# First token tile of a decoder trunk: another order of its attention and of the start of its expert stream

## The chip, the cores and the metric

One core of a Trainium2 chip runs the whole program in one launch. The metric is the device time of one execution in microseconds (us). TensorE (PE in the profile) has two levels of clock, 1.2 and 2.4 GHz; the profile gives the granted clock as a share of the upper one.

## The reference

Two layers over 256 tokens of width 1024. Cut to what matters:

```python
for i in range(DEPTH):
    h = h + token_mixer(rms_norm(h), ...)   # 4 forgetting heads | 4 stick-breaking heads | 4 latent heads, then w_o
    h = h + peer_ffn(rms_norm(h), ...)      # below
    h = h + per_layer_embedding(h, p[i], ...)
return rms_norm(h)

def chunk(xc):                               # peer_ffn for 128 tokens
    q = (xc @ w_query).reshape(c, 8, 2, 64)
    scores = einsum('chpd,hpnd->chpn', q, sub_keys)           # 128 keys a half
    s1, i1 = top_k(scores[:, :, 0], 16); s2, i2 = top_k(scores[:, :, 1], 16)
    top_s, top_j = top_k(s1[..., :, None] + s2[..., None, :], 16)   # 16 of 256 pairs
    ids = ...                                                  # 8 heads x 16 rows of 16384 a token
    pre = einsum('chkd,cd->chk', expert_u[ids], xc)
    return einsum('chk,chkd->cd', softmax(top_s) * gelu(pre), expert_v[ids])
```

Each token picks 128 expert rows of 8 KB (u and v side by side); these gathered rows are most of the bytes that the program reads.

## The kernel before, in words

The 256 tokens are two tiles of 128 tokens; with two layers there are four steps s (0 to 3), two tiles a layer. A step has these parts: **front** (norm, transpose, product with `w_in`, slab by slab of 128 rows), **leave** (the low-rank "latent" columns are copied out, transposed and normalised, and the forget gates summed up), **rest** (the three attentions, the product with `w_out`, the query product), and **choose** (scores against the keys, top 16, expert numbers, gates). For step 0 choose has five chunks of one or two heads.

The chosen rows come in 512 gathers, 128 a step. Gather n fills slot n % 8 of the tile `ring` with one row for each token. POOL issues it once the step's expert numbers are there and the slot is free. DVE then makes the dot with the tokens (`experts` on DVE), ACT makes gelu, gate and a diagonal matrix (`experts` on ACT), PE multiplies the v half into the accumulator `acc` (`experts` on PE) and thereby frees the slot (`row_used`).

All this is ordered by hand: `walk` runs the same sequence of parts on each engine, and each call of `turn()` within a part sends some of the stream's rows between the part's instructions. How many is read from `window_turns`: the sum of the numbers so far, as a share of the window's sum, times 128. So window 0 streams the rows of step 0 while step 1 is prepared, and so on. PE stays two rows behind these numbers and ACT one.

Before window 0 nothing streams: front, leave, rest and choose(0, 0) of step 0 run alone, with a counter `ahead` in place of `turn`. The eight slabs of `w_in` lie in the eight slots of `ring` at that time, so a slot's first gather also waits until step 1 has used its slab (`slab_used`). Step 1's product with `w_in` is in two parts. Its first columns (queries and keys of two attentions, eight matmuls a slab, "the columns" below) go into `acc` and are made by PE under step 0's attention; ACT copies them out of `acc` (`copy_heads(1)`). Its other columns (three matmuls a slab) are made after choose(0, 0)'s key products, and give the slots free. In the kernel before they go into `acc` as well, and step 1's leave follows at once, ahead of `begin(0)`, which loads h into `acc` and opens the stream.

Of the kernel before, what the change touches and what calls it, by code (L numbers as in the profile page):

```python
# [55 lines left out]
HALF = ROPE // 2  # L56
TAIL_COLS = D // 4
# [43 lines left out]
HEAD = [0.7] * 6  # L101
# [20 lines left out]
class Shares:  # L122


    def __init__(self, stream, step):
        self.stream, self.step, self.turns, self.n = stream, step, window_turns(step), 0
        self.sent = stream.early if step else 0
# [13 lines left out]
class Stream:  # L141


    def __init__(self, body, behind=0, early=0):
        self.body, self.behind, self.early = body, behind, early
# [6 lines left out]
def walk(stream, parts):  # L152

    def nothing():
        pass

# [31 lines left out]
def trunk(nc, x, p_t, pos, gains, forget_b, ffn_g, final_g, w_in, w_latent, w_out, w_query, keys,  # L188
          rows, w_ple, w_gate, consts, out):
    with ExitStack() as ctx:  # L190
# [121 lines left out]
        def score(hp, s):  # L312
# [3 lines left out]
            if s == 0:  # L316
                b, col = ((0, 0), (1, 0), (0, 1), (0, 2), (1, 1), (1, 2), (0, 3), (0, 0))[hd]
# [50 lines left out]
        latent_copied = sem("latent_copied")  # L368
        rotated_ready = sem("rotated_ready")
# [63 lines left out]
        def front_banks(s):  # L433

            return [acc[:, 0, :], acc[:, 1, :], acc[:, 0, :], acc[:, 1, :]] if s == 1 else [b[:, :] for b in bank[2:6]]
# [114 lines left out]
        def _(pe):  # L550
# [29 lines left out]
            def begin(w):  # L580
# [4 lines left out]
                else:  # L585
                    next_of(heads_ready, 2)
# [88 lines left out]
            def ahead():  # L675
# [6 lines left out]
                first = {10: (0, 2), 12: (2, 3), 14: (3, 5), 16: (5, 8)}.get(n, (0, 0))  # L682
                if n == 10:
                    next_of(hT_ready, 2)
                for k in range(*first):
# [4 lines left out]
            def leave(s, turn):  # L690

                l, t = layer_tile(s)
                cum, turned_lat = leave_banks(s)
                turn()
                next_of(normed)
                for k in range(3):
                    last = pe.transpose(turned_lat[:, k * P:(k + 1) * P], lat[:, k * P:(k + 1) * P], ident)
                last.then_inc(latent_turned, 1)
                turn()
# [7 lines left out]
                last.then_inc(cum_ready, 1)  # L707
                turn()
# [8 lines left out]
            def project_out(s, k):  # L717
# [8 lines left out]
                for c in range(2):  # L726
# [4 lines left out]
                    if kept:  # L731
                        last.then_inc(out_half, 1)
                if not kept:
                    release(last)

            def query_group(g):

                heads = range(*CHUNKS[0][g])
                for k in range(KT // 2):
# [10 lines left out]
                last.then_inc(query_half, 1)  # L750

            def keys_group(g):

                next_of(query_ready)
                if g >= 2:
                    pe.wait_ge(scores_read, g - 1)
# [7 lines left out]
            def rest(s, turn):  # L764
                l, t = layer_tile(s)
                if s == 1:
                    next_of(lift_copied, 2)
                    pe.wait_ge(scores_read, len(CHUNKS[0]))
                else:
                    next_of(latT_ready)  # L770
                    next_of(cum_copied)
# [4 lines left out]
                for k in range(2):  # L776
                    pe.matmul(bank[2][:, 0:384], latT[:, k, :], w[:, k * 384:(k + 1) * 384], start=(k == 0), stop=(k == 1))
                for c in range(2):
# [3 lines left out]
                turn()  # L782
                head_scores(s, qTf, kTf, HD, True)
                turn()
                next_of(rotated_ready)
                next_of(latent_copied, 4)
# [4 lines left out]
                turn()  # L791
                next_of(peak_ready)
# [7 lines left out]
                turn()  # L800
                turn()
# [29 lines left out]
                if s == 0:  # L831
                    project_out(s, 1)
                turn()
                turn()
                next_of(normed)
                if s == 0:
                    for k in range(KT // 2, KT):
                        last = pe.transpose(bank[2][:, k % 4 * P:k % 4 * P + P], y[:, k * P:(k + 1) * P], ident)
                    last.then_inc(turned, 1)
                else:  # L840
# [12 lines left out]
                if s == 0:  # L853
# [5 lines left out]
                    next_of(heads_ready, 6)  # L859
                    for k in range(KT):  # L860
                        project(1, 1, k, ring[:, k, :], hT_next).then_inc(slab_used, 1)
# [38 lines left out]
            def choose(s, c, turn):  # L900
                for i in range(len(CHOOSE)):
                    if (s, c, i) == (0, 1, 0):
                        next_of(latT_ready)
                        next_of(cum_copied)
                        query_group(2)
                        keys_group(2)
                    if (s, c, i) == (0, 1, 4):
                        query_group(3)
                    if (s, c, i) == (0, 2, 0):
                        keys_group(3)  # L910
                    if (s, c, i) == (0, 2, 1):
                        query_group(4)
                    if (s, c, i) == (0, 2, 3):
                        keys_group(4)
                    if (s, c, i) == (0, 2, 4):
                        pe.wait_ge(pT_in[0], 16)
                        products(0, 0, weights(), bank[2:4]).then_inc(lift_made, 1)
                    if (s, c, i) == (0, 3, 3):
# [109 lines left out]
        def _(act):  # L1028
# [38 lines left out]
            def copy_heads(s):  # L1067
# [3 lines left out]
                for b, qT, kT in zip(front_banks(s), (qTf, qTs), (kTf, kTs)):  # L1071
# [10 lines left out]
            def ahead():  # L1082
# [6 lines left out]
                if n == 22:  # L1089
                    next_of(ahead_heads)  # L1090
                    copy_heads(1)
# [5 lines left out]
            def leave(s, turn):  # L1097
# [12 lines left out]
                act.activation(zf[:, 2, :], zf[:, 2, :], ACT.Ln, bias=1.0).then_inc(forget_ln, 1)  # L1110
# [743 lines left out]
```

## Time and profile before

| | us |
|---|---|
| median of 3 runs | 1545.66 |
| the three runs | 1541.93, 1545.66, 1546.18 |
| the profiled execution | 1542.88 |
| its span (first to last instruction) | 1541.1 |

The span is 1.8 us under the profiled execution's own time, and that execution is 2.78 us under the median. Engine rows give the start, the duration and what an engine had waited for; rows of stretches give each engine's busy time, PE's granted clock, the mean busy share of the 16 DMA engines, and the bytes that they moved.

### The profile page before, as it was taken

How to read it: one execution, taken by the hardware profiler on the slowest of the kernel's cores; microseconds unless marked ns; L12 is line 12 of the kernel's file. 1: busy time of each engine (PE TensorE's matmuls, PEld its weight loads, DVE VectorE, ACT ScalarE, POOL GpSimd, SP SyncE). 2: the span in 40 equal slices, each digit the busy share in tenths (PEclk: the TensorE clock that was granted, in tenths of full speed). 3: DMA queues.
4: the chain of work that ended last, by engine and by line, in shares of the span. 5: the costliest groups of instructions: out<-in, count | busy, mean ns of one | idle time of the engine just before them, and what ended most of it. 6: DMA issues, size and time to landing. Idle time of an engine off the chain costs nothing.

```text
span 1541.1 us, 18383 instructions
## 1 busy us (share of the span) xinstructions
PE 1140.1 (74%) x6396; PEld 446.9 (29%) x6396; DVE 1041.7 (68%) x2668; ACT 575.3 (37%) x1801; POOL 587.0 (38%) x516
## 2 busy tenths in 40 slices
PE   8987677796668865788657887699565877766776
PEld 6753123351113522334112343245011311111112
DVE  3489987679976245667998536757799564545455
ACT  0514466233334145423334325733234343333332
POOL 0023544445433233435544333343354353343330
PEclk9999888996669977789688997899577886666568
DMA  9189999999999999999999999999999999999994
GB/s 361 58 317 361 422 421 380 403 408 421 421 421 397 418 417 419 421 417 402 421 421 411 417 418 420 404 399 418 419 421 420 368 422 421 421 421 422 421 421 172
DMA packets 90253, 607.35 MB, mean 394 GB/s; under 512 B 9904, under 2 KB 10416, under 8 KB 24624
## 3 DMA queue, kind: packets, MB, share of 16 engines
q0 software_dynamic: 73728, 536.90, 84.6%
q1 hardware_dynamic: 16272, 69.02, 11.3%
q8 instruction: 50, 0.82, 0.2%
q10 hardware_dynamic: 160, 0.26, 0.1%
q14 instruction: 43, 0.35, 0.1%
HBM read 605.09 MB, written 1.05 MB: 393 GB/s over the span
## 4 chain that ended last, share of the span: by engine, by line
DMA 39%; PE 27%; DVE 22%; ACT 5%; issue 4%; POOL 2%; SPq 0%; POOLq 0%; ACTq 0%; DVEq 0%
DMA ring<-in_rows,ids 38%; DVE ring L1280 11%; PE acc L576 9%; PE bank L728 2%; PE bank L954 2%; PE bank L872 2%; POOL ring L543 2%; PE bank L609 2%; PE bank L644 1%; DVE wb L1580 1%; DVE top_i L1574 1%; DVE top_i L1589 1%; ACT diag L1044 1%; PE bank L614 1%; ACT act_w L1041 1%
## 5 line engine op out<-in xcount | busy, mean ns | idle before, releaser
L543 POOL DMA_INDIRECT ring<-in_rows,ids x512 | 586.8, 1146 | 917.5 <-PE acc L576 755.4
L576 PE MATMUL acc<-ring,diag 64*64 64x512 f32 x3968 | 681.3, 795 | 307.2 <-ACT diag L1044 305.2
L1280 DVE CUSTOM_DVE_ANT_0 ring<-ring,xc 128x1024 f32<-128x1024 f32 x504 | 608.7, 1224 | 384.2 <-DMA ring<-in_rows,ids 380.1
L1035 ACT ACTIVATE gel<-pre 128x1 f32<-128x1 f32 x512 | 103.4, 202 | 787.2 <-DVE pre L1280 773.3
L576 PEld LDWEIGHTS acc<-ring,diag 64*64 64x64 f32 x3968 | 138.1, 160 | 793.4 <-ACT diag L1044 691.5
L1044 ACT ACTIVATE diag<-cst,act_w 128x64 f32<-128x64 f32 x512 | 178.1, 348 | 16.7
L1041 ACT ACTIVATE act_w<-gate,gel 128x1 f32<-128x1 f32 x512 | 150.7, 294 | 16.7
L728 PE MATMUL bank<-wring,hT 128*128 128x512 f32 x96 | 46.0, 623 | 3.7 <-DVE hT L1322 2.9
L872 PE MATMUL bank<-hT,held 128*128 128x128 f32 x384 | 46.1, 278 | 2.0 <-DVE hT L1319 2.0
L872 PEld LDWEIGHTS bank<-hT,held 128*128 128x128 f32 x384 | 43.8, 192 | 11.9 <-issue 7.3
L1280 DVE DVE_READ_ACCUMULATOR2_ANT pre<- 128x1 f32 x512 | 41.9, 82 | 0.0
L954 PE MATMUL bank<-wring,hT 128*128 128x512 f32 x88 | 41.8, 618 | 0.1
L609 PE MATMUL bank<-hT,wring 128*128 128x128 f32 x256 | 35.6, 296 | 2.8 <-DVE hT L1322 2.8
L609 PEld LDWEIGHTS bank<-hT,wring 128*128 128x128 f32 x256 | 32.5, 206 | 16.4 <-issue 11.8
L571 PE MATMUL acc<-ring,diag 128*64 128x512 f32 x64 | 23.0, 810 | 7.1 <-ACT diag L1044 7.1
L1035 ACT ACT_TABLE_LOAD x21 | 26.9, 1283 | 0.5 <-DVE pre L1280 0.2
L728 PEld LDWEIGHTS bank<-wring,hT 128*128 128x128 f32 x96 | 17.9, 196 | 29.7 <-issue 23.2
L593 PE MATMUL bank<-cst,xc 128*128 128x128 f32 x32 | 8.0, 397 | 22.0 <-DVE xc L1546 22.0
L954 PEld LDWEIGHTS bank<-wring,hT 128*128 128x128 f32 x88 | 16.5, 198 | 24.2 <-issue 23.3
L1651 DVE TENSOR_TENSOR wa<-y,cst 128x1024 f32<-128x1024 f32 (+1 forms) x17 | 19.8, 1162 | 0.6
L1655 DVE TENSOR_REDUCE y<-wa 128x64 f32<-128x1024 f32 (+1 forms) x17 | 19.7, 1157 | 0.6
L1654 DVE TENSOR_TENSOR wa<-wa,top_i 128x1024 f32<-128x1024 f32 (+1 forms) x17 | 19.6, 1155 | 0.0
(284 smaller groups left out, 1058.2 us busy)
## 6 DMA issues: line engine op xcount, KB each, us to landing
wring<-in_w_in SPq DMA_DIRECT2D x16, 978.0 KB, 9.5
wring<-in_w_out SPq DMA_DIRECT2D x12, 1024.0 KB, 20.4
wring<-in_w_gate SPq DMA_DIRECT2D x11, 1024.0 KB, 13.3
held<-in_w_query SPq DMA_DIRECT2D x8, 1024.0 KB, 18.0
ring<-in_rows,ids POOLq DMA_INDIRECT x512, 14.7
ring<-in_w_in SPq DMA_DIRECT2D x8, 978.0 KB, 14.3
held<-in_w_out SPq DMA_DIRECT2D x2, 1024.0 KB, 12.1
held_latent<-in_w_latent SPq DMA_DIRECT2D x2, 768.0 KB, 16.1
```

Source lines behind the costliest of these rows:

```text
L543: pool.indirect_dma_start(out=ring[:, n % RING, :], out_offset=None, in_=rows, in_offset=bass.IndirectOffsetOnAxis(ap=index, axis=0),).the ...
L571: last = pe.matmul(acc[rows_of(c), r, :], diag[:, j, :], ring[:, j, D:][:, cols_of(c)], start=False, stop=True, skip_group_check=True)
L576: last = pe.matmul(acc[rows_of(c), r, :], diag[rows_of(r), j, :], ring[rows_of(r), j, D:][:, cols_of(c)], start=False, stop=True, skip_gro ...
L609: last = pe.matmul(b[i][:, col * P:(col + 1) * P], w[:, c0:c0 + P], hT_s[:, k, :], start=(a and col == 0), stop=z, skip_group_check=True)
L728: last = pe.matmul(out_banks(s)[g][0][c][:, :], hT[:, 2 * k + a, :], w[:, a * D + c * 512:a * D + c * 512 + 512], start=(first and a == 0) ...
L872: last = pe.matmul(bank[2 + half][:, hd % 4 * P:hd % 4 * P + P], w[:, a * D + hd * P:a * D + (hd + 1) * P], hT[:, 2 * k + a, :], start=(k ...
L954: last = pe.matmul(bank[2 + c][:, :], hT[:, 2 * k + a, :], w[:, a * D + c * 512:a * D + c * 512 + 512], start=(k == 0 and a == 0), stop=(k ...
L1035: act.activation(gel[:, j:j + 1], pre[:, j:j + 1], ACT.Gelu).then_inc(gelued, 1)
L1041: act.activation(act_w[:, j:j + 1], g, ACT.Copy, scale=gel[:, j:j + 1]).then_inc(weighted, 1)
L1044: act.activation(diag[:, j, :], block_id, ACT.Copy, scale=act_w[:, j:j + 1]).then_inc(diag_ready, 1)
L1280: dve.tensor_tensor_reduce(out=u, in0=u, in1=x, scale=1.0, scalar=0.0, op0=ALU.mult, op1=ALU.add, accum_out=pre[:, j:j + 1]).then_inc(dott ...
L1651: link(dve.tensor_tensor(rows, parts.unsqueeze(2).broadcast_to([P, 2 * n * TOPK, TOPK]), iota.unsqueeze(1).broadcast_to([P, 2 * n * TOPK, ...
```

## The change

- **Columns of step 1** (`columns`): one slab in step 0's leave, one ahead of the stick-breaking scores, and slabs 2 to 7 in one piece behind the transposes of the forgetting attention's weights. `AHEAD = KT` means that none is left for later.
- **Step 0's attention:** ACT loads the table for exponentials right after the sines; DVE, not ACT, copies out the stick-breaking heads (`stick_heads`); ACT's logarithm for the forget gates comes behind its copies, and the sums (`sums`) come inside the latent products; ACT copies part of the latent queries.
- **Output of step 0:** the first two norms and the first of the three additions to h (`add_out(0, 0)`) stand ahead of DVE's last attention step; PE makes half of the second product, the last transposes (`turn_rest`), then the other half.
- **Start of window 0:** step 1's other columns go to banks 4 and 5 and no longer wait for `copy_heads(1)`; step 1's leave moves behind choose(0, 1) and takes turns; `begin(0)` follows choose(0, 0) at once. ACT there makes three rows, then `copy_heads(1)`, and PE's load of h waits for all six copies.
- **Shares:** window 0's numbers ahead of step 1's rest go from 45.6 of 167.0 to 56.4 of 177.8. Query and key products of chunks 2 to 4 are spread over the turns of the chunk before, and the two per-layer-embedding products are one chunk later.

```diff
+AHEAD = KT
+FIRST = 3
-HEAD = [0.7] * 6
+HEAD = [2.0] + [1.4] * 5
+LATE_LEAVE = [2, 1.5, 2.5]
-    turns = HEAD + CHOOSE * 3 if w == 0 else EMBED
+    turns = HEAD + LATE_LEAVE + CHOOSE * 3 if w == 0 else EMBED
     parts["choose"](0, 0, ahead)
-    parts["leave"](1, nothing)
     for w in range(STEPS):
         parts["begin"](w)
         if w == 0:
             for c in range(1, len(CHUNKS[0])):
                 parts["choose"](0, c, turn)
+                if c == 1:
+                    parts["leave"](1, turn)
...
 # PE, begin(0) and ahead()
-                    next_of(heads_ready, 2)
+                    next_of(heads_ready, 6)
-                first = {10: (0, 2), 12: (2, 3), 14: (3, 5), 16: (5, 8)}.get(n, (0, 0))
+            def columns(first, end):
+                if first == 0:
+                    next_of(hT_ready, 2)
+                for k in range(first, end):
+                    last = project(1, 0, k, ring[:, k, :], hT_next)
+                    if k == KT - 1:
+                        last.then_inc(ahead_heads, 1)
...
 # PE, rest(0)
+                if s == 0:
+                    columns(1, 2)
                 next_of(peak_ready)
...
                 turn_probs(s, fox_s)
                 turn()
+                if s == 0:
+                    columns(2, KT)
...
-                    project_out(s, 1)
+                    project_out(s, 1, turn_rest)
...
 # ACT, begin(0)
                     act.activation(table_spare[:], ident[:, 0:1], ACT.Gelu).then_inc(act_done, 1)
                     next_of(act_done)
+                    act.wait_ge(gate_ready, 1)
+                    for k in range(FIRST):
+                        experts(0, k)
+                    next_of(ahead_heads)
+                    copy_heads(1)
...
 # DVE, rest(0), after copy_group(1, l)
+                    next_of(group_in, 2)
+                    for i in range(2):
+                        squares(y[:, i * 256:(i + 1) * 256], i, wa[:, 512:768], 256)
+                    rsqrt(2)
+                    next_of(row_gain_in, 16)
+                    add_out(0, 0)
```

**PE under step 0's attention.** The matmuls `acc<-xc` are the columns of step 1, eight to a slab; L789 and L795 (L818 and L826 in the changed kernel) are the transposes of the latent heads and the stick-breaking scores, L636 (L638) the transposes of the forgetting weights, L644 (L646) their product with the values. Before:

```order
L789 MATMUL bank<-cst,wb 96x128 x8
L609 MATMUL acc<-xc,ring 128x128 x16
L795 MATMUL bank<-qTs,kTs 128x256 x2
L636 MATMUL bank<-cst,wa 128x128 x4
L609 MATMUL acc<-xc,ring 128x128 x24
L644 MATMUL bank<-vf,wa 128x64 x4
L807 MATMUL bank<-wb,cst 128x512
```

and in the changed kernel:

```order
L818 MATMUL bank<-cst,wb 96x128 x8
L611 MATMUL acc<-xc,ring 128x128 x8
L826 MATMUL bank<-qTs,kTs 128x256 x2
L638 MATMUL bank<-cst,wa 128x128 x4
L611 MATMUL acc<-xc,ring 128x128 x48
L646 MATMUL bank<-vf,wa 128x64 x4
L840 MATMUL bank<-wb,cst 128x512
```

Six slabs, not three, now stand in one piece ahead of the product with the values.

**DVE at the end of step 0's attention.** L1349 (L1383) is the second group's gain, L1512 and L1513 (L1571 and L1572) divide the latent attention's output, L1620 is an addition to h. Before:

```order
L1349 TENSOR_TENSOR hT<-bank,gn 128x256 [waits group_turned]
L1512 RECIPROCAL den<-den 128x4 [waits probs_ready,attended]
L1513 TENSOR_TENSOR y<-bank,den 128x512 [waits dve_done]
L1520 TENSOR_TENSOR hT<-bank,gn 128x512 [waits turned]
L1302 ISA wa,ssq<-y 128x256 [waits group_in]
```

and in the changed kernel, behind L1383, two squares and the eleven instructions of an inverse root, of which the last stands here:

```order
L1329 SCALAR_TENSOR_TENSOR inv<-inv 128x2 [waits dve_done]
L1620 SCALAR_TENSOR_TENSOR h<-bank,inv,h 128x512 [waits weight_used,row_gain_in,dve_done]
L1620 SCALAR_TENSOR_TENSOR h<-bank,inv,h 128x512 [waits dve_done]
L1571 RECIPROCAL den<-den 128x4 [waits probs_ready,attended,dve_done]
L1572 TENSOR_TENSOR y<-bank,den 128x512 [waits dve_done]
L1579 TENSOR_TENSOR hT<-bank,gn 128x512 [waits turned]
```

The squares, the root and two additions moved ahead of the division, whose result PE's last transposes wait for.

**PE where the stream opens.** L614 (L616) is the last of step 1's other columns, L697 (L714) the latent transposes of step 1's leave, L588 (L590) the load of h into `acc`, L746 (L768) a query product, L760 (L783) a key product, L576 (L578) a row of the stream. Before:

```order
L614 MATMUL acc<-ring,xc 128x512
L697 MATMUL bank<-cst,wa 128x128 [waits normed]
L697 MATMUL bank<-cst,wa 128x128 x2
L701 MATMUL bank<-logf,cst 128x4 [waits logf_ready]
L703 MATMUL bank<-logf,cst 128x4
L704 MATMUL bank<-cst,logf 4x128
L706 MATMUL bank<-cst,logf 4x128
L588 MATMUL acc<-h,cst 64x512 [waits heads_ready]
L588 MATMUL acc<-h,cst 64x512 x3
L746 MATMUL bank<-hT,held 128x128 [waits cum_copied,latT_ready]
L746 MATMUL bank<-hT,held 128x128 x15
L760 MATMUL bank<-held_keys,y 128x128 [waits scores_read,query_ready]
```

(behind it come a second query product and then the first row), and in the changed kernel:

```order
L616 MATMUL bank<-ring,xc 128x512
L590 MATMUL acc<-h,cst 64x512 [waits heads_ready]
L590 MATMUL acc<-h,cst 64x512 x3
L768 MATMUL bank<-hT,held 128x128 x16
L578 MATMUL acc<-ring,diag 64x512 [waits diag_ready]
L578 MATMUL acc<-ring,diag 64x512 x3
L578 MATMUL acc<-ring,diag 64x512 [waits diag_ready]
L578 MATMUL acc<-ring,diag 64x512 x3
L783 MATMUL bank<-held_keys,y 128x128 [waits scores_read,query_ready]
```

One query product, not two, stands ahead of the stream's first row now, and the leave of step 1 (L714) comes six rows later; the load of h waits for ACT's copies.

## Rows read from the trace of the kernel before

**Rows 1.** The page: the gathers' queue, and the costliest groups' row of DVE's dots.

```profile
q0 software_dynamic: 73728, 536.90, 84.6%
...
L1280 DVE CUSTOM_DVE_ANT_0 ring<-ring,xc 128x1024 f32<-128x1024 f32 x504 | 608.7, 1224 | 384.2 <-DMA ring<-in_rows,ids 380.1
```

**Rows 2.** Stretches: length; PE, PEld, DVE, ACT, POOL busy; clock, DMA share, GB/s.

```profile
102.00:120.00 18.00, 15.19 (x96) 11.20 (x95) 14.78 (x72) 6.92 (x15) 6.88 (x7) 0.91 0.98 393
120.00:125.00 5.00, 5.00 (x47) 2.58 (x45) 4.76 (x15) 2.96 (x8) 1.47 (x2) 1.00 0.81 292
125.00:155.00 30.00, 22.44 (x140) 8.37 (x136) 29.17 (x101) 13.32 (x39) 13.75 (x12) 0.89 0.96 365
155.00:230.00 75.00, 50.11 (x292) 16.73 (x288) 67.76 (x198) 39.66 (x114) 35.75 (x29) 0.84 1.01 421
230.00:280.00 50.00, 40.39 (x258) 20.53 (x254) 35.75 (x73) 27.65 (x82) 24.42 (x20) 0.86 0.96 376
480.00:1500.00 1020.00, 741.82 (x4069) 257.43 (x4067) 653.40 (x1532) 381.07 (x1227) 412.59 (x368) 0.78 1.01 416
```

**Rows 3.** The chain of waits, 36 to 66 us: start, duration, what.

```profile
38.82 1.28 ACT L1108
...
52.06 3.57 PE acc L609 x32
...
56.93 5.36 PE acc L609 x48
```

**Rows 4.** Short stretches, columns as in rows 2.

```profile
38.33:62.29 23.96, 22.05 (x177) 20.56 (x178) 11.49 (x42) 15.55 (x33) 0.00 (x0) 1.00 0.01 3
44.42:47.33 2.91, 2.54 (x8) 1.63 (x9) 2.50 (x16) 0.12 (x1) 0.00 (x0) 1.00 0.00 0
71.27:73.52 2.25, 2.10 (x11) 1.57 (x12) 0.87 (x2) 2.15 (x7) 0.00 (x0) 1.00 0.84 279
107.38:110.93 3.55, 2.60 (x19) 1.23 (x19) 3.40 (x18) 3.05 (x6) 2.83 (x3) 0.93 0.98 408
109.87:116.47 6.60, 6.37 (x41) 4.93 (x40) 5.95 (x31) 0.59 (x2) 0.94 (x1) 0.74 1.00 421
115.46:116.74 1.28, 1.01 (x10) 0.81 (x8) 1.14 (x9) 0.18 (x1) 0.00 (x0) 1.00 0.97 410
117.89:123.79 5.90, 5.90 (x56) 4.49 (x59) 5.52 (x23) 4.60 (x10) 0.94 (x1) 1.00 0.89 369
368.00:373.00 5.00, 2.78 (x12) 0.30 (x8) 4.90 (x23) 0.84 (x3) 1.57 (x2) 0.50 1.02 423
```

**Rows 5.** DVE in order of time: start, duration, line, operation.

```profile
70.34 0.42 DVE L1349 TENSOR_TENSOR hT<-bank,gn 128x256 f32<-128x256 f32 x1 [2.87 <-PE bank L714]
...
72.83 0.69 DVE L1513 TENSOR_TENSOR y<-bank,den 128x512 f32<-128x512 f32 x1
...
80.95 3.90 DVE L1543 SCALAR_TENSOR_TENSOR h<-bank,inv,h 128x512 f32<-128x512 f32 x5
...
86.26 0.69 DVE L1546 TENSOR_TENSOR xc<-h,row_gain 128x512 f32<-128x512 f32 x1
...
104.22 0.17 DVE L1669 TENSOR_TENSOR gate<-best_v,gsum 128x16 f32<-128x16 f32 x1
```

**Rows 6.** POOL's gathers in order of time: the first, the ninth and the fourteenth.

```profile
100.01 1.80 POOL L543 DMA_INDIRECT ring<-in_rows,ids  x1 [99.56 <-PE acc L614]
...
122.81 0.94 POOL L543 DMA_INDIRECT ring<-in_rows,ids  x1 [11.98 <-PE acc L576]
...
136.19 1.84 POOL L543 DMA_INDIRECT ring<-in_rows,ids  x1 [3.90 <-PE acc L576]
```

**Rows 7.** PE in order of time: two rows of the stream.

```profile
121.41 1.09 PE L576 MATMUL acc<-ring,diag 64*64 64x512 f32 x8
...
370.08 1.99 PE L576 MATMUL acc<-ring,diag 64*64 64x512 f32 x8 [1.28 <-ACT diag L1044]
```

**Rows 8.** Waits in 215 to 300 us: sum, times, longest.

```profile
DVE ring L1280 <- DMA ring<-in_rows,ids: 23.9, 15, 3.0
```

More of the change, by code:

```diff
@@ L126, in __init__ @@
         self.stream, self.step, self.turns, self.n = stream, step, window_turns(step), 0
-        self.sent = stream.early if step else 0
+        self.sent = stream.early if step else stream.first
     def __call__(self):
@@ L141, with __init__ @@
 class Stream:
-    def __init__(self, body, behind=0, early=0):
-        self.body, self.behind, self.early = body, behind, early
+    def __init__(self, body, behind=0, early=0, first=0):
+        self.body, self.behind, self.early, self.first = body, behind, early, first
     def __call__(self, step, a, b):
@@ L688, in ahead, with sums @@
                         last.then_inc(ahead_heads, 1)
-            def leave(s, turn):
+            def sums(s):
                 l, t = layer_tile(s)
[L693 to L699, printed above, removed]
+                cum = leave_banks(s)[0]
                 next_of(logf_ready)
@@ L707, in leave @@
                 last.then_inc(cum_ready, 1)
+            def leave(s, turn):
+                l, t = layer_tile(s)
+                turned_lat = leave_banks(s)[1]
+                turn()
+                next_of(normed)
+                for k in range(3):
+                    last = pe.transpose(turned_lat[:, k * P:(k + 1) * P], lat[:, k * P:(k + 1) * P], ident)
+                last.then_inc(latent_turned, 1)
+                turn()
+                if s == 0:
+                    columns(0, 1)
+                    return
+                sums(s)
                 turn()
@@ L715, in turn_group, with project_out @@
                 last.then_inc(group_turned, 1)
-            def project_out(s, k):
+            def project_out(s, k, between=None):
                 l, t = layer_tile(s)
@@ L732, in project_out, with turn_rest, query_group @@
                         last.then_inc(out_half, 1)
+                    if between and c == 0:
+                        between()
                 if not kept:
                     release(last)
-            def query_group(g):
+            def turn_rest():
+                next_of(normed)
+                for k in range(KT // 2, KT):
+                    last = pe.transpose(bank[2][:, k % 4 * P:k % 4 * P + P], y[:, k * P:(k + 1) * P], ident)
+                last.then_inc(turned, 1)
+            def query_group(g, first=0, end=KT // 2):
                 heads = range(*CHUNKS[0][g])
-                for k in range(KT // 2):
+                for k in range(first, end):
                     if g == 0:
@@ L831, in rest @@
                 if s == 0:
-                    project_out(s, 1)
+                    project_out(s, 1, turn_rest)
                 turn()
                 turn()
[L835 to L840, printed above, removed]
+                if s > 0:
+                    next_of(normed)
                     turn_rows(y)
@@ L1281, in experts, with rsqrt @@
                                          op0=ALU.mult, op1=ALU.add, accum_out=pre[:, j:j + 1]).then_inc(dotted, 1)
-            def rsqrt(n, done=dve_done, half=ssq):
-                v = half[:, 0:n]
-                g, a, b = (inv[:, i, 0:n] for i in range(1, 4))
+            def rsqrt(n, done=dve_done, half=ssq, at=0):
+                v = half[:, at:at + n]
+                g, a, b = (inv[:, i, at:at + n] for i in range(1, 4))
                 link(dve.tensor_scalar(g.bitcast(U32), v.bitcast(U32), 1, None, ALU.logical_shift_right))
@@ L1553, in rest, with add_out @@
                     turn()
+            def add_out(s, i):
+                l, t = layer_tile(s)
+                xs = xc[:, s % 2, :]
+                banks, slab = out_banks(s)[i]
+                if i < 2:
+                    wait_products(dve, "out", s, slab)
+                for c in range(2):
+                    if i == 2:
+                        next_of(out_half)
+                    part = h[:, t, c * 512:(c + 1) * 512]
+                    link(dve.scalar_tensor_tensor(out=part, in0=banks[c][:, :], scalar=inv[:, 1, i:i + 1],
+                                                  in1=part, op0=ALU.mult, op1=ALU.add))
+                    if i == 2:
+                        dve.tensor_tensor(xs[:, c * 512:(c + 1) * 512], part, row_gain[:, c * 512:(c + 1) * 512],
+                                          ALU.mult).then_inc(normed, 1)
             def scale_rows(s):
```

177 lines of the change are left out of this document (95 added, 82 removed).

## The prediction

> **What bounds the kernel now.** I read the stretches first. From 155 us on the 16 DMA engines are busy all the time (share 1.01) and move 421 GB/s, and from 480 to 1500 us they still move 416 [rows 2]. So nearly the whole span is a queue of gathers: 536.90 MB in 512 of them [rows 1] is 1.049 MB each, 2.49 us at 421 GB/s. An edit is worth what it takes out of the time in which that queue moves less. Two such places lie where this change works: the time up to the first gather, issued at 100.01 us [rows 6], and 120 to 155 us, where 292 and then 365 GB/s were moved [rows 2]. Against 421 the second place costs (421 - 292) / 421 x 5 = 1.5 us and (421 - 365) / 421 x 30 = 4.0 us. A third one is nearby, 230 to 280 us with 376 GB/s: 5.3 us, under step 1's attention.
>
> The chain of waits then tells what holds the first gather: in step 0's attention it is PE's columns for step 1, two slabs in 3.57 us and three in 5.36 us, up to 62.29 us [rows 3]. A slab is 1.79 us of PE.
>
> **Step 0's attention.** The shorter waits here (a table load of 1.28 us [rows 3] off the path, copies shared between ACT and DVE, sums put inside the latent products) let the forgetting weights be transposed some us earlier. But the same eight slabs still stand ahead of the product with the values, six of them (10.7 us) in one piece. From 38.33 to 62.29 us PE was busy 22.05 of 23.96 us [rows 4], at full clock. The new order takes no work out of that stretch, so its end can come 1.9 us earlier at most, and that only if PE never waits. About 1.1 us of this idle time is PE waiting for the latents to be copied out at its very start, which stays. The new order has waits of its own (the sums' copy ahead of the forgetting scores, the peaks, the exponentials), each a few tenths. I take +0.2 us for the end of the block, with bounds of -1.9 and +0.7. This is where the edits' gain goes: into PE's block.
>
> **End of step 0's attention.** DVE now makes two squares, an inverse root and two additions ahead of the division. Squares and root of the same kind took 2.91 us [rows 4] (3.0 with the wider second square), an addition 3.90 / 5 = 0.78 us [rows 5]: 4.6 us in all. They start when L1349 ends (70.76 + 0.2) and end at 75.6; the division and its product add 0.9, so y is there at 76.5, where it was at 73.52. PE is through with the first half of its second product by then (half of four matmuls of 0.9 us), so it waits some 2 us, transposes (0.6 us) and goes on with that half and the two last products, 1.8 + 3.6 + 3.6 us: its last one ends at about 86.0. DVE adds and scales behind it, 0.78 + 0.69 us, to 87.4; before, this ended at 86.95 [rows 5]. So the DVE time taken off the end is paid for by PE's wait, and the first gather comes +0.5 us later all told, at 100.5. If PE doesn't wait there, this term is -1.5 instead; with both bounds the first gather moves by -3.4 to +1.2 us.
>
> **Start of the stream.** Choose(0, 0) ends at 104.4 [rows 5], now 104.9. Ahead of the third dot DVE has the first and the second eight of the next keys (3.55 us in rows 4, less 0.6 for two instructions of the leave), the pair sums (1.28) and three dots of 1.2 [rows 1, 4]: 112.8. ACT makes that row (0.9, an estimate from its three instructions) and then the six copies, 2.25 [rows 4]: 116.0. PE waits for them, since h is loaded over the columns; then load and query product take 6.60 as they did [rows 4] and the first row 1.1 [rows 7]. The first slot comes free at about 123.7; it was 122.8, when the ninth gather was issued [rows 6].
>
> Behind PE there queue ACT's copy of the queries, its table load and exponential, and DVE's gate: DVE comes to that wait at about 119.9 (112.8, two more dots, and the rest of the choice, 5.90 less one dot in rows 4) and gets it at 124.5, a stall of 4 to 5 us. It costs nothing while the gathers are the bound: with it, DVE reaches step 1's attention about 10 us later but six rows further on, and six rows are 15 us of gathers.
>
> What the gathers lose: eight are issued at once and last until 123.1 (from 102 to 120 us 7.1 MB of 8.4 came [rows 2], the rest takes 3.1 us), now 123.6. The ninth's bytes flowed 1.8 us behind its issue (the 1.5 us lost from 123.1 on), so now from 125.5: 1.9 us of gap for 1.5. After that each gather has to be issued 1.8 us ahead of its turn. Before, the fourteenth was issued at 136.19 [rows 6] for a turn at 137.1, and the next such gap came three gathers later; about half of the 4.0 us are these two. With the new shares rows are released at about 125, 127, 128, 129.5, 131, 132 and 137 us (each the later of DVE's dot, ACT's 0.9 us and PE's order), so gathers ten to sixteen all stand 3 us or more ahead of their turns. I give back 3.0 of the 4.0 us, between 2.1 (the late gathers alone) and 4.0.
>
> **Step 1's attention and after.** Window 0's numbers now put 56.4 / 177.8 x 128 = 40.6 rows ahead of step 1's rest, where they put 45.6 / 167.0 x 128 = 34.9. Its hops get 26.6 for 28.4. Where attention, not gathers, sets the pace (230 to 280 us), a row fewer leaves the DMA idle for up to 2.49 us. DVE still waits 23.9 us for gathers between 215 and 300 us [rows 8], so most of that is slack; I take 0.5 us of loss, from 0 to 7.7 (1.8 rows of the hops and 1.3 of the projection).
>
> **The sum**, against the profiled execution: 1542.88 + 0.5 + 0.4 - 3.0 + 0.5 = 1541.3. That execution was 2.8 us under the median of the runs, so 1544.1; I say 1544.0. A measurement of this kernel tells a change from none at about 0.3%, 4.6 us, so this is "same" (its own range: 1541 to 1548).
>
> A rule that speaks against the change: in the trace a row of the stream takes 1.99 us of PE where the clock granted is 0.50 (368 to 373 us) and 1.09 at 121 us [rows 4, 7], and load and query product were made at a mean of 0.74 behind PE's waits in step 1's leave [rows 4]. The Trainium skill, "TensorE: Matmul & The Clock Gate", Part 1, says that an idle array falls to half its clock and gets the full one back only after it has worked for a while; the trace agrees.
>
> **The rivals.**
> - *Cold PE.* Its pause ahead of the load of h grows from about 2 us in pieces to 9 us in one (106.7 to 116.0). At 0.50 all through, load and query product take 6.60 x 0.74 / 0.50 = 9.8, 3.2 us more, all of it in the gap: 1547.2. For it: that pause. Against it: the level may rise as early as before. Still "same".
> - *Slower: step 1's attention sets the pace.* If DVE's 23.9 us of waiting for gathers go, since it arrives 10 us later, the 3.1 rows fewer leave 7.7 us of DMA idle, not 0.5: 1551.2. It decides from some 5 us of such loss on. Against it: DVE is 15 us of gathers further on when it arrives.
> - *Faster: both thin places fill.* The whole 4.0 us come back, PE doesn't wait for y (-2.0 on the first gather), and half of the 5.3 us in 230 to 280 go as well, since the ring is fuller on entry: 1544.0 - 1.0 - 2.0 - 0.5 - 2.6 = 1537.9; any two of these are enough to pass 1541.
> - *It does nothing.* The rows move earlier and wait for the same queue: 1545.7.
>
> **How the numbers follow.** My forecast 0.50, cold PE 0.13, nothing 0.06 (all within 0.3%), both places fill 0.18, attention sets the pace 0.13. That is faster 0.18, same 0.69, slower 0.13. The range goes from 1539 to 1550: it takes in most of the faster case and stops short of the slower one.
>
> **What would show it.** Six slabs in one piece of 10.7 us that ends at 62 to 63 us, with DVE's lower-triangle work done some us before. A wait of PE of about 2 us ahead of its last transposes, and the first gather at 100 to 101 us. PE idle from 107 to 116 us, a clock under 0.8 behind that, the ninth gather at 123 to 125 us, and a DVE wait of 4 to 5 us for ACT's exponential. From 126 to 155 us 400 GB/s or more. I'm wrong if the first gather moves by more than 1.5 us, if 126 to 155 us still shows 365 GB/s, or if 230 to 300 us moves clearly less or more than it did.

## The result, and the profile after

| | before | changed |
|---|---|---|
| median of 8 runs each, us | 1543.28 | 1550.19 |
| lowest to highest, us | 1541.93 to 1546.18 | 1545.96 to 1552.45 |
| ratio to before, 95% interval | | 1.0038 (1.0024 to 1.0051) |
| profiled execution and its span, us | 1542.88, 1541.1 | 1552.45, 1550.7 |

The change makes the kernel 0.4% slower; 1544.0 was forecast. The changed kernel's profiled execution is the longest of its eight, 2.3 us over their median.

The stretches of the changed kernel, in the columns and nearly the cuts of [rows 2] (195 to 205 us is a piece of the row above it):

```profile
102.00:120.00 18.00, 7.62 (x32) 3.98 (x30) 15.44 (x60) 6.39 (x18) 9.60 (x8) 0.75 0.86 347
120.00:125.00 5.00, 5.00 (x26) 4.56 (x23) 2.50 (x6) 0.00 (x0) 0.00 (x0) 0.53 1.00 419
125.00:126.00 1.00, 1.00 (x11) 1.00 (x10) 0.00 (x0) 0.00 (x0) 0.00 (x0) 1.00 0.22 74
126.00:129.00 3.00, 3.00 (x31) 1.36 (x34) 0.55 (x4) 2.61 (x4) 1.07 (x2) 1.00 0.00 0
129.00:130.00 1.00, 0.85 (x8) 0.00 (x0) 1.00 (x1) 0.96 (x3) 0.81 (x1) 1.00 0.94 131
130.00:155.00 25.00, 18.12 (x135) 7.83 (x135) 23.26 (x86) 14.40 (x43) 12.77 (x12) 0.93 1.00 417
155.00:230.00 75.00, 55.28 (x294) 20.54 (x295) 69.19 (x227) 35.90 (x103) 31.94 (x26) 0.80 1.00 407
195.00:205.00 10.00, 9.26 (x60) 2.94 (x60) 9.72 (x44) 4.31 (x14) 4.96 (x5) 1.00 0.90 320
230.00:280.00 50.00, 35.53 (x243) 18.18 (x242) 35.68 (x59) 32.65 (x88) 23.02 (x19) 0.85 0.99 388
480.00:1500.00 1020.00, 735.05 (x4077) 257.94 (x4075) 651.45 (x1529) 380.69 (x1221) 410.37 (x366) 0.78 1.01 414
```

The thin place at 125 to 155 us ([rows 2]: 365 GB/s) is gone from 130 us on (417). But ahead of it stands a hole in which nothing moves at all, 126 to 129 us, and a new one comes at 195 to 205 us.

PE in order of time, in the columns of [rows 7], with what ended each wait:

```profile
51.54 10.88 PE L611 MATMUL acc<-xc,ring 128*128 128x128 f32 x96
...
76.45 0.70 PE L755 MATMUL bank<-cst,y 128*128 128x128 f32 x4 [2.01 <-DVE y L1572]
...
118.53 1.98 PE L590 MATMUL acc<-h,cst 64*64 64x512 f32 x8 [10.38 <-ACT kTs L1104]
120.44 5.87 PE L768 MATMUL bank<-hT,held 128*128 128x128 f32 x32
...
222.21 2.90 PE L802 MATMUL bank<-held_latent,wa 128*128 128x384 f32 x4 [4.00 <-issue]
```

Three waits are to be seen, each with slow matmuls behind it: for y (2.01 us), for ACT's copies of the heads (10.38 us), and a third one, of 4.00 us, ahead of step 1's latent products. The clock behind the first two, in the stretches' columns:

```profile
77.00:80.00 3.00, 3.00 (x5) 1.29 (x5) 2.57 (x10) 0.00 (x0) 0.00 (x0) 0.50 1.02 414
...
120.00:124.00 4.00, 4.00 (x20) 3.56 (x17) 2.50 (x6) 0.00 (x0) 0.00 (x0) 0.50 1.01 422
```

POOL's gathers, the first and the ninth, against [rows 6]:

```profile
101.97 1.80 POOL L545 DMA_INDIRECT ring<-in_rows,ids  x1 [101.52 <-PE bank L616]
...
127.63 0.94 POOL L545 DMA_INDIRECT ring<-in_rows,ids  x1 [13.90 <-PE acc L578]
```

They come 2.0 and 4.8 us later than before.

To follow the loss beyond this point, I added up what the DMA engines moved from 30 us on (the GB/s of successive stretches of 10 us, times their length) and asked of each trace at what time it had moved so many MB. The differences from the trace of the kernel before, in us (the lag), with the time at which the kernel before had moved as much:

| trace | 20 MB (121 us) | 30 MB (150 us) | 120 MB (371 us) | 200 MB (563 us) | 590 MB (1503 us) |
|---|---|---|---|---|---|
| changed | +4.9 | +1.9 | +7.1 | +5.9 | +9.6 |
| changed, a second trace (run `again`) | +4.9 | +2.2 | +6.5 | +5.5 | +6.9 |

The 3 us that the shares were to win back are won back between 20 and 30 MB. Then 4.3 to 5.2 us are lost up to 120 MB, in both traces: 1.6 and 1.5 us of it up to 80 MB (273 us), and 3.6 and 2.9 us from there to 371 us, at the end of step 1's attention and in the output and query products behind it. What comes after 200 MB differs between the two traces of one kernel (+3.7 and +1.4): that part is not the change's alone.

### The profile page after: what moved, and what is told of

Read it like the earlier page. It is cut to its first block, busy times and chain, and to the rows that moved or that the text cites. A ratio compares the mean times of both kernels' runs of the same rounds, so it can differ in the third digit from the quotient of the medians.

```text
span 1550.7 us, 18402 instructions
## 1 busy us (share of the span) xinstructions
PE 1137.8 (73%) x6396; PEld 453.8 (29%) x6396; DVE 1043.4 (67%) x2678; ACT 577.7 (37%) x1802; POOL 583.1 (38%) x516
## 4 chain that ended last, share of the span: by engine, by line
DMA 37%; PE 27%; DVE 22%; ACT 6%; issue 5%; POOL 2%; POOLq 0%; ACTq 0%; DVEq 0%
DMA ring<-in_rows,ids 37%; DVE ring L1314 10%; PE acc L578 9%; PE bank L902 3%; PE bank L741 3%; POOL ring L545 2%; PE bank L611 2%; PE bank L981 2%; PE bank L616 1%; DVE wb L1651 1%; ACT diag L1071 1%; PE bank L646 1%; ACT act_w L1068 1%; DVE top_i L1660 1%; ACT L1062 1%
## 5 line engine op out<-in xcount | busy, mean ns | idle before, releaser
L578 PE MATMUL acc<-ring,diag 64*64 64x512 f32 x3968 | 669.6, 784 | 307.2 <-ACT diag L1071 302.4
L578 PEld LDWEIGHTS acc<-ring,diag 64*64 64x64 f32 x3968 | 138.6, 159 | 778.4 <-ACT diag L1071 666.9
L590 PE MATMUL acc<-h,cst 64*64 64x512 f32 x32 | 6.2, 852 | 20.6 <-ACT kTs L1104 10.4
L1620 DVE SCALAR_TENSOR_TENSOR h<-bank,inv,h 128x512 f32<-128x512 f32 x24 | 18.0, 750 | 4.6 <-PE bank L741 4.0
```

Of the source, the lines that this page charges most:

```text
L578: last = pe.matmul(acc[rows_of(c), r, :], diag[rows_of(r), j, :], ring[rows_of(r), j, D:][:, cols_of(c)], start=False, stop=True, skip_gro ...
```

## The experiments

The experiments were run in three groups, whose own runs of the kernel before had medians of 1545.28, 1545.49 and 1544.69 us (1543.28 in the table above); so ratios are compared, not times. The last columns are lags of the traces, as in the table above.

| run | ratio to before, 95% | median, us | first gather | ninth | lag at 30 MB | at 120 MB |
|---|---|---|---|---|---|---|
| changed kernel | 1.0038 (1.0024 to 1.0051) | 1550.19 | 101.97 | 127.63 | +1.9 | +7.1 |
| again | 1.0028 (1.0016 to 1.0040) | 1550.05 | 102.31 | 128.36 | +2.2 | +6.5 |
| warm | 1.0013 (1.0000 to 1.0025) | 1546.95 | 100.42 | 123.47 | -2.0 | +4.5 |
| copies_first | 0.9984 (0.9970 to 0.9998) | 1542.13 | 101.94 | 114.62 | -3.1 | -0.9 |
| squares_idle | 1.0012 (1.0002 to 1.0022) | 1546.41 | 101.48* | 126.16* | -0.1* | +2.6* |
| both | 0.9983 (0.9971 to 0.9995) | 1542.55 | 101.39* | 114.05* | -3.8* | +0.1* |
| both_oldhead | 0.9979 (0.9967 to 0.9991) | 1542.15 | 98.11 | 118.78 | -4.3 | -2.2 |
| both_ahead2 | 0.9965 (0.9953 to 0.9978) | 1539.73 | 93.25 | 117.10 | -8.4 | -6.3 |
| both_ahead5 | 0.9938 (0.9920 to 0.9956) | 1536.16 | 92.64 | 111.97 | -11.5 | -8.6 |
| after_lift | 1.0005 (0.9991 to 1.0019) | 1544.94 | 100.41 | 126.89 | +0.9 | +1.0 |
| after_oldhead | 1.0057 (1.0039 to 1.0075) | 1553.40 | 100.58 | 128.87 | +6.8 | +8.6 |
| ahead5_lift | 0.9921 (0.9900 to 0.9942) | 1533.43 | 96.09* | 115.41* | -9.0* | -7.6* |
| ahead5_oldhead | 0.9954 (0.9938 to 0.9971) | 1537.82 | 92.72 | 113.20 | -8.6 | -6.6 |

(*) In these three traces the kernel's first slab came 2.1 us late, at the very start, and all that follows is some 3.4 us late; see the last section.

**again.** No edit.

> The changed kernel once more, unchanged, to see what of its lag repeats. Theory A (cause: PE's two pauses): first gather at 102.0 and ninth at 127.6 come again within 0.3 us, and the stream is whole from 133 us on; the losses after 270 us (3.6 us between 273 and 378 us, 2 to 3 us after 800 us) are chance and come out another way by 2 us or more. Rival B (the losses after 190 us belong to the change, its shares and its later products): they repeat within 0.5 us, the hole at 195 to 205 us and that at 340 to 360 us too.

The start and the loss between 30 and 120 MB repeat (4.3 us against 5.2); the holes that rival B named come again and are weaker (390 GB/s, not 320, at 195 to 205 us; 378, not 352, at 340 to 360 us, where the kernel before has 410); the end comes out 2.7 us another way. So something costs time between 150 and 371 us as well; what comes later is not shown to be the change's.

**warm.** Useless matmuls ahead of PE's two waits.

```diff
             def turn_rest():
+                for _ in range(2):
+                    pe.matmul(bank[2][:, :], cst[:, 0:P], cst[:, 0:512], start=True, stop=True)
                 next_of(normed)
...
                 else:
+                    for _ in range(11):
+                        pe.matmul(bank[2][:, :], cst[:, 0:P], cst[:, 0:512], start=True, stop=True)
                     next_of(heads_ready, 6)
```

> The changed kernel with 13 useless 128x512 matmuls added on TensorE: two ahead of its wait for y (2.0 us) and eleven ahead of its wait for the heads' copies (10.4 us). Nothing that ends a wait is touched; only the clock behind the waits can change. Theory A (the start is late because the clock falls to 0.50 in PE's two waits): the three half-speed microseconds behind y go, so the first gather comes 1.5 us sooner (101.97 to 100.5), and load and query product take 5 us instead of 7.85, so the ninth gather comes at about 123.3 instead of 127.6; the time falls by 3 to 4.5 us, to about 1546. Rival B (what paces the kernel lies later, in step 1's attention and its thinner share of rows): the ninth gather moves as said, but the time stays at 1549 to 1551. Rival C (the useless matmuls themselves hold PE up): first gather at 102 or later.

PE in the run warm: the eleven useless matmuls stand in the first row (two records for each, some missing), then the wait, load and query product.

```profile
107.72 8.32 PE L589 MATMUL bank<-cst 128*128 128x512 f32 x19
117.29 1.09 PE L592 MATMUL acc<-h,cst 64*64 64x512 f32 x8 [1.25 <-ACT kTs L1108]
118.31 3.84 PE L772 MATMUL bank<-hT,held 128*128 128x128 f32 x32
```

Load and query product now take 4.9 us in place of 7.8 (6.3 to 7.8 in the five traces with this wait and no useless matmuls), and the ninth gather comes 4.2 us sooner, as theory A had it. The first gather comes 1.55 us sooner, but that can be chance: in two traces without these matmuls the clock stayed up behind y as well (see the wait for y, below). The ratio falls by 0.0015 to 0.0025; against the run `again` alone the intervals overlap. More work on PE, and an earlier stream: the clock behind ACT's copies is a cause by itself. But from 30 to 120 MB this run loses 6.5 us: rival B is right about that part.

**copies_first.** ACT's copies ahead of its table load and its first rows.

```diff
                 if w == 0:
+                    next_of(ahead_heads)
+                    copy_heads(1)
                     act.activation(table_spare[:], ident[:, 0:1], ACT.Gelu).then_inc(act_done, 1)
...
                     for k in range(FIRST):
                         experts(0, k)
-                    next_of(ahead_heads)
-                    copy_heads(1)
                     return
```

> The changed kernel with ACT's six copies of tile 2's heads put ahead of its table load and its three first rows. Theory A (the gap of 4.6 us at 125 to 130 us is ACT's order: PE waits for copies that stand behind the third dot): the copies are done by 107.7, PE loads h at 108.0 without a wait, the query product ends by 113.5, the ninth gather is issued by 115 and the gap is gone; the time falls by 4 to 5 us, to about 1546. Rival B (step 1's attention and the later holes set the time): the gap goes, but the time stays at 1549 or more. First gather unmoved at 102.

PE in this run (its query product, at full clock, as in the run warm):

```profile
108.06 1.09 PE L590 MATMUL acc<-h,cst 64*64 64x512 f32 x8
109.07 3.84 PE L768 MATMUL bank<-hT,held 128*128 128x128 f32 x32
```

No wait, the ninth gather 13 us sooner, no hole; the largest single step, 0.44 to 0.54% by the ratios, 7 to 8 us. ACT's rows pay nothing for it: in the changed kernel DVE's first dot was through only at 109.7 us, behind these copies' new place.

**squares_idle.** DVE's squares and root go into its wait of 2.9 us for PE's transposes, the additions behind the division.

```diff
+                    next_of(group_in, 2)
+                    for i in range(2):
+                        squares(y[:, i * 256:(i + 1) * 256], i, wa[:, 512:768], 256)
+                    rsqrt(2)
                     copy_group(1, l)
-                    next_of(group_in, 2)
...
-                    next_of(row_gain_in, 16)
-                    add_out(0, 0)
...
 # behind the division
+                if s == 0:
+                    next_of(row_gain_in, 16)
+                    add_out(0, 0)
```

> The changed kernel with DVE's two squares and inverse root put into its 2.9 us wait for PE's transposes, and its two additions put behind the division again. Theory A: y is there at about 73.8, PE doesn't wait for it and its clock stays up, the second half of xc ends at 87.0 instead of 88.9 and the first gather is issued at about 100.0 instead of 101.97; the time falls by 2 us, to about 1548. Rival B (later holes take it back): 1550. Rival: DVE's additions behind the division are late for the third and fourth product, and the first gather stays above 101.

PE doesn't wait for y and its clock stays up. The first gather was at 101.48 in a trace that began 3.4 us late; in both_oldhead, which has the same edit and a punctual start, it is at 98.11, 1.9 us ahead of the kernel before. The ratio falls by 0.0016 to 0.0026 (the intervals of this run and of `again` overlap).

**both.** The two edits together.

> Both edits of the two runs before together. Theory A: first gather at 100.0, ninth by 113, no gap; the stream is some 4 us ahead of the kernel before at 150 us, and the time falls by 6 to 7 us, to 1543.5, as the kernel before has it, or under it if the holes after 190 us were a consequence of the late start. Rival B (the later holes are the change's own): the stream gets its 6 us at 150 us, and loses them by 360 us: 1548 to 1550.

The time is that of copies_first alone. From 30 to 120 MB the trace loses 3.9 us: the start is mended, what comes behind 150 us isn't.

**both_oldhead and after_oldhead.** One line in the kernel both, and in the changed kernel:

```diff
-HEAD = [2.0] + [1.4] * 5
+HEAD = [0.7] * 6
```

> The kernel of the run named both, with the six shares of step 1's first turns back at 0.7, as the kernel before has them. If the prediction's step on 125 to 155 us holds (the shares release rows in time): that stretch moves 370 to 385 GB/s and not 410 or more, and the time rises by 2 to 3 us over both (1542.5), to 1545. Rival (the shares only move rows, and step 1's attention pays for them): the early loss of 2 to 3 us is there, but 200 to 380 us gives as much back, and the time stays at 1542 to 1543.

> The changed kernel with the six shares of step 1's first turns back at 0.7. By the prediction's step (3.0 us won back at 126 to 155 us for 0.5 us lost under step 1's attention) the time rises by 2 to 3 us, to 1552 or 1553. Rival E (what the shares give at the start, step 1's attention pays): 130 to 155 us moves less than 421 GB/s, 200 to 380 us gives 2 us or more back, and the time stays within 1.5 us of 1550.

In both, the old shares lose 2.3 us at 120 to 140 us (360, 362, 375, 395 GB/s in stretches of 5 us, where both has 423 to 428), and the time doesn't change. In the changed kernel the medians put their cost at 0.19 to 0.29%, 3 to 4.5 us, in the direction of the prediction's step; against the first runs of the changed kernel the intervals overlap, and the traces have 1.5 to 2.1 us at 120 MB. Rival E's time (within 1.5 us of 1550) is not borne out, but the rest of it is: there is a thinner start, and a later place that gives back. The lags show where (the change of the lag between two marks, in us; minus is won against the kernel before; one trace each):

| kernel | 20 to 30 MB (121 to 150 us): new shares | old shares | 100 to 120 MB (322 to 371 us): new shares | old shares |
|---|---|---|---|---|
| changed (two traces), after_oldhead | -2.9, -2.7 | +3.0 | +2.3, +0.7 | -1.2 |
| both*, both_oldhead | -5.0 | -2.7 | +2.4 | -1.2 |
| both_ahead5 (below), ahead5_oldhead | -4.9 | -1.9 | +2.0 | -1.1 |

The new shares win 2.3 to 5.9 us at the start and lose 1.9 to 3.6 us around step 1's query product, where they leave fewer rows. A stretch of it, 340 to 350 us, in the changed kernel and then in after_oldhead:

```profile
340.00:350.00 10.00, 10.00 (x88) 8.02 (x88) 4.75 (x7) 1.73 (x5) 4.40 (x4) 1.00 0.91 351
```

```profile
340.00:350.00 10.00, 10.00 (x97) 7.58 (x97) 4.94 (x8) 3.35 (x11) 3.73 (x4) 1.00 1.01 419
```

Of the ten traces with the new shares, nine lose 0.4 to 3.5 us from 100 to 120 MB (both_ahead2 wins 0.6); the three with the old ones win 1.1 to 1.2. So the shares pay where they win more at the start than they lose here: in the changed kernel they do, in both the two nearly cancel.

**after_lift.** The two embedding products a chunk earlier, in banks 4 and 5, so that they need not wait for the query products' banks.

```diff
-                    if (s, c, i) == (0, 3, 5):
+                    if (s, c, i) == (0, 2, 5):
                         pe.wait_ge(pT_in[0], 16)
-                        products(0, 0, weights(), bank[2:4]).then_inc(lift_made, 1)
-                    if (s, c, i) == (0, 4, 2):
+                        next_of(heads_ready, 2)
+                        products(0, 0, weights(), bank[4:6]).then_inc(lift_made, 1)
+                    if (s, c, i) == (0, 3, 5):
                         next_of(lift_copied, 2)
-                        release(products(0, 1, weights(), bank[2:4]))
+                        release(products(0, 1, weights(), bank[4:6]))
...
 # ACT
-                if (s, c) in ((0, 3), (0, 4)):
+                if (s, c) in ((0, 2), (0, 3)):
```

> The changed kernel with the two embedding products one chunk earlier again (into banks 4 and 5, free by then) and ACT's copies of them behind chunks 2 and 3 again. Theory D (the lag that the changed kernel gathers between 150 and 380 us, 4.3 to 5.2 us in two traces, comes in part from PE's wait of 3.4 to 4.0 us ahead of step 1's latent products, for ACT's last copy of these products, and from the half clock behind it): the wait goes, the latent products start 3 us sooner or more, the lag gathered there falls to 2 to 3 us and the time falls by 2 to 3 us, to about 1547. Rival E (DMA is full in that stretch, so the wait is hidden): the wait goes and the time stays at 1549 to 1551.

What PE waited for from 206 to 230 us (sum, times, longest), the changed kernel first, then after_lift:

```profile
PE acc L578 <- ACT diag L1071: 5.7, 2, 3.9
PE bank L802 <- issue: 4.0, 1, 4.0
```

```profile
PE acc L578 <- ACT diag L1071: 4.5, 2, 3.9
```

The wait is gone, and the latent products start there at

```profile
217.28 1.56 PE L801 MATMUL bank<-held_latent,wa 128*128 128x384 f32 x4
```

4.9 us sooner than at L802 in the changed kernel and in 1.56 us for 2.90. The loss from 30 to 120 MB is 0.1 us, not 4.3 to 5.2, and the ratio falls by 0.0023 to 0.0033: theory D, and more than it asked for. What it mends lies ahead of 273 us (80 MB): there the trace wins 2.3 us from 30 MB on, where the changed kernel loses 1.6 and 1.5. From 80 to 120 MB it still loses 2.4 us.

**both_ahead2, both_ahead5, ahead5_lift, ahead5_oldhead.** On the kernel both: slabs from `AHEAD` (2 or 5) on get their columns just ahead of their own last product, not under the attention.

```diff
-AHEAD = KT
+AHEAD = 5
...
-                    columns(2, KT)
+                    columns(2, AHEAD)
```

> The kernel of the run named both, with six of the eight slabs' columns taken out of step 0's attention and put beside the slabs' last products, each slab just ahead of its own (as the code's rule for slabs from AHEAD on has it). Theory A (with the pauses gone, PE's block of 10.7 us is what holds the first gather): the ids come about 10 us sooner, first gather at 91; the slabs then come free every 3.4 us, the eighth at 108; the ninth gather at 114 to 115, with a gap of some 4 us before it; the stream is 6 to 8 us ahead of both at 30 MB and the time falls by 5 to 8 us, to 1535 to 1537. Rival B (the start is made up for later, whatever it is): 1541 or more. Rival C (DVE's and ACT's own chains are the bound in the attention once the block is gone): first gather at 95 or later, and 2 to 4 us gained.

> As the run before it, with three slabs put beside instead of six. Theory A: 5.4 us out of the attention, first gather at 96, the eighth slab free at 108 as before, so that the eight gathers flow without a pause until 118 and the ninth, at 114 to 115, follows without a gap; 6 us ahead of both at 30 MB, time 1536 to 1538, within 1.5 us of the run with six. Rival B: 1541 or more.

> The kernel of the run both_ahead5 with the products one chunk earlier, as in the run after_lift. Theory D: as there, 1.5 to 3 us less than 1536.2, so 1533 to 1535. Rival E: 1536 to 1537.

> The kernel of the run both_ahead5 with the six shares back at 0.7. By the prediction's step: 2 to 3 us more than 1536.2, 1538 to 1539. Rival E: 1535 to 1537, with a thinner 110 to 145 us and a fuller 200 to 380 us.

Taking three slabs out of the block moves the first gather to 92.64 us, 5.5 us ahead of both_oldhead (98.11, with a punctual start), which is what three slabs take. Six move it no further (93.25): PE's block has stopped being what the expert numbers wait for. With six, the slabs come free only every 3.4 us and the ninth gather is five us later than with three. By the ratios six gain some 3 us on both, not the 5 to 8 of theory A, and three gain 7, as expected; the two intervals touch at their ends (0.9953 to 0.9956). So three slabs beside and five under the attention are the better cut; theory A was right on the direction, and wrong in holding the two for alike. With the products a chunk earlier as well, ahead5_lift is the fastest kernel here, 0.8% under the kernel before (0.9921), and 1.1 to 1.2% under the changed one by the ratios. Of ahead5_lift against both_ahead5, and of the old shares in it (ahead5_oldhead), the intervals overlap: both go the expected way, neither is shown.

## Why the prediction was wrong, step by step

Of the three signs of being wrong that it named, two came: the first gather moved by 1.96 us, and 126 to 155 us moved 364 GB/s as a whole (369 before), since the hole took what the shares gave. The third did not come (230 to 300 us moved 385 GB/s, 388 before), though the step that failed lies around that stretch.

- **The block of six slabs** ends at 62.42 us (51.54 + 10.88), for 62.29: +0.1, forecast +0.2. Right: the new order gains nothing ahead of it.
- **The wait for y** is 2.01 us, forecast 2. But the last xc was to end at 87.4, and in DVE's rows below it ends at 88.90 (88.21 + 0.69): the clock was 0.50 from 77 to 80 us. The step treated a 2 us wait as 2 us. In the runs after_lift and after_oldhead, whose code is the same here, PE waits 2.0 us too, the clock stays at 1.00 from 77 to 80 us, and the first gather comes at 100.41 and 100.58: the forecast of 100.5 to a tenth. So the term was +0.5, and in three of five such traces (the two of the changed kernel and copies_first) the clock adds 1.5. What decides between the two isn't shown. The Trainium skill, "TensorE: Matmul & The Clock Gate", Part 1, says that the number of slow matmuls at a kernel's start differs between runs of the same kernel; these traces show the like in the middle of a kernel, with the clock at 0.50 or at 1.00 behind the same wait of 2.0 us.

```profile
75.70 0.69 DVE L1572 TENSOR_TENSOR y<-bank,den 128x512 f32<-128x512 f32 x1
...
88.21 0.69 DVE L1623 TENSOR_TENSOR xc<-h,row_gain 128x512 f32<-128x512 f32 x1
...
115.30 0.08 DVE L1314 DVE_READ_ACCUMULATOR2_ANT pre<- 128x1 f32 x1
...
128.38 0.17 DVE L1736 TENSOR_REDUCE gsum<-best_v 128x1 f32<-128x16 f32 x1 [5.77 <-ACT best_v L1224]
```

- **The start of the stream.** The mechanism was right and its size too small: the copies were done at 118.47 us for 116.0 (2.0 us from the late first gather; the third dot ended at 115.38 for 112.8), load and query product took 7.8 us for 6.60, and the ninth gather came at 127.63 for 123.7. The gap is about 4.5 us (1 - 74/421 in the microsecond from 125, three whole ones, 1 - 131/421 in the next), for 1.9. The rival of a cold PE stood with 3.2 us and a chance of 0.13; it happened, and made 1.2 us here beyond the mean clock of 0.74 that the step had reckoned with. DVE's stall for ACT's exponential was to be 4 to 5 us; it is 5.77.
- **The shares** give back 3.0 us (lag +4.9 to +1.9; +2.2 in the second trace), as forecast, from 130 us on. That the number fits is in part luck: against the old shares in the same kernel (after_oldhead, which loses 3.0 there) they are worth 5.7 to 5.9 us.
- **"Step 1's attention and after"** was the step that failed. It was to lose 0.5 us; 4.3 to 5.2 us went between 150 and 371 us. DVE's wait for gathers in 215 to 300 us did fall, from 23.9 us [rows 8] to 10.3:

```profile
DVE ring L1314 <- DMA ring<-in_rows,ids: 10.3, 9, 1.9
```

That is what the slower rival asked for, and its 1551.2 is close to the 1550.2 measured. Its cause, fewer rows for step 1, is a part of the loss: 1.9 to 3.5 us between 322 and 371 us, by the traces with the old shares above. But it isn't the whole of it, and the close number is in part luck: after_lift has the same rows and shares, its DVE waits for gathers no longer than the changed kernel's (10.8 us), and it loses 0.1 us. What was missing from the sum is an edit that the change's list names and that the prediction gave no price: the embedding products a chunk later. ACT copies the second of them out behind the last turns of choose(0, 4), and PE's latent products of step 1 wait for that copy (4.00 us, up to 222.21), then run at half clock. ACT's copy in the changed kernel, and the latent products in the kernel before:

```profile
221.05 1.06 ACT L1234 ACTIVATE lifts<-bank 128x512 f32<-128x512 f32 x2
```

```profile
202.95 1.56 PE L777 MATMUL bank<-held_latent,wa 128*128 128x384 f32 x4
```

Step 1's attention was to be reached about 10 us later, with six rows (15 us of gathers) more behind it; PE's latent products start 19.3 us later, and in after_lift 14.3. The two causes add up to more than 4.3 to 5.2 us, so something in this stretch also gained; that was not followed. An embedding product also takes PE 3.70 us at full clock, and 5.42 where the clock was at 0.50 as it began, with up to four rows queued behind it:

```profile
189.50 5.42 PE L926 MATMUL bank<-wring,lifts 128*128 128x512 f32 x8
194.85 3.66 PE L578 MATMUL acc<-ring,diag 64*64 64x512 f32 x32
```

The hole at 195 to 205 us comes right behind. That the product makes it isn't shown: in after_lift one of 5.50 us stands at 188.60, and 195 to 205 us moved 415 GB/s.
- **The sum**: +2.0 for the first gather, +2.9 for the gap, -3.0 for the shares and about +5 for what follows 150 us is +6.9 at 120 MB; the profiled trace has +7.1 there, and by medians the whole change is +6.9. The forecast was -1.6 for the same four terms (+0.5, +0.4, -3.0, +0.5), so the last one is the largest miss, 4.5 of 8.5 us. What remains open is why two mended waits together (both) are no faster than one (copies_first).

## What to carry to other kernels

A pause of PE is priced with the half clock behind it, above all where the next thing waits for PE: load and query product went from 4.9 to 7.8 us. When one engine's work is moved behind a stream that it also serves (ACT's copies behind its first rows), all that needs the work waits for the stream's data. Every edit in the list gets a price, those too that only move a small product one chunk: follow its last reader to the next wait. Work given to one place of a fixed stream is taken from another: price both places, each by what moves there.

## What the runs showed of the hardware that was not expected

- Behind the same wait of 2.0 us PE's clock stood at about 0.50 for some 3 us in three of five traces, and at 1.00 in the other two. Such a fall cost some 1.5 us on the path to the first gather.
- In three of fourteen traces the first slab of weights came 2.1 us late; PE stood still, came back at half clock, and the attention's block ended 3.4 us late. In the run squares_idle:

```profile
11.84 2.84 PE L611 MATMUL bank<-hT,ring 128*128 128x128 f32 x16 [2.11 <-DMA ring<-in_w_in]
```

Both may explain why executions of one kernel spread over 4 to 10 us here; that was not tested.
